# Routing stage: later shared units in three split passes, one-hot rows built eight at a time, first block's rows fetched inside the stage

### What is the reference?

```python
def swiglu(x, w_gate, w_up, w_down):
    return (silu(x @ w_gate) * (x @ w_up)) @ w_down
...
x = x + g1 * mix
h = rms_norm(x) * (1 + sc2) + sh2
hf = h.reshape(b * t, d)
top_idx, top_w = route(hf, w_router, router_bias)      # 64 experts, 8 per token
ffn = swiglu(hf, w_sh_gate, w_sh_up, w_sh_down) + routed_experts(hf, top_idx, top_w, ...)
x = x + g2 * ffn
...
def routed_experts(h, top_idx, top_w, w_gate, w_up, w_down):
    # pairs (token, expert) sorted by expert, padded to blocks of 128 rows of one expert
    # per block: rows gathered, swiglu with that expert's weights (1024 -> 256 -> 1024),
    # times the weight, added to the tokens' rows
```

### Which lines change?

Units 2 to 7 take fp32r operands in two parts each, in three passes (high by high, high by low, low by high), in place of one plain fp32 product. ScalarE writes the high parts, GpSimd the low parts; the low part of the weights takes the place of the raw weights, so it waits for unit 1. Eighteen one-hot products follow each of units 2 to 5, none units 6 and 7. VectorE writes eight `hp` rows with one compare; `hc` stays one at a time. `place_x` is made as soon as the last one-hot product is done; then GpSimd gathers the rows of block 0 into a buffer that it cleared before. The silus of units 6 and 7 come last. The stage of the experts gathers block 1 alone.

```diff
-        EACH = NT * TOPK // (len(units) - 2)
+        EACH = NT * TOPK // (len(units) - 4)
...
                         else:
                             pe.wait_ge(sh_done, q - 1)
-                        for half, v in enumerate((wg, wu)):
-                            for k in range(KT):
-                                last = pe.matmul(ph(q)[:, half, 0:CH], v[:, k, f * P:(f + 1) * P], h2T[:, k, c * CH:(c + 1) * CH],
-                                                 start=(k == 0), stop=(k == KT - 1))
+                            pe.wait_ge(sx_lo, c)
+                            pe.wait_ge(sw_lo, 2 * f + 2)
+                            for half in range(2):
+                                for k in range(KT):
+                                    for pw, px in PASSES:
+                                        last = pe.matmul(ph(q)[:, half, 0:CH], sh_w[half][pw][:, k, f * P:(f + 1) * P],
+                                                         x_split[px][:, k, (c - 1) * CH:c * CH],
+                                                         start=(k == 0 and (pw, px) == PASSES[0]), stop=(k == KT - 1 and (pw, px) == PASSES[-1]))
...
-                        for n in range((q - 2) * EACH, (q - 1) * EACH):
+                        for n in range((q - 2) * EACH, min((q - 1) * EACH, NT * TOPK)):
...
+                    def shared_x_hi(c):
+                        act.copy(x_split[0][:, :, (c - 1) * CH:c * CH], h2T[:, :, c * CH:(c + 1) * CH]).then_inc(sx_hi, 1)
                     sigmoid(NT - 2)
+                    act.wait_ge(mixed, NT)
+                    shared_x_hi(1)
                     gate(0)
                     evac(NT - 1)
                     sigmoid(NT - 1)
-                    for q in range(1, len(units)):
+                    act.wait_ge(h2_ready, NT)
+                    act.wait_ge(sh_loaded, 32)
+                    for half, v in enumerate((wg, wu)):
+                        act.copy(sh_w[half][0], v[:, :, :]).then_inc(sw_hi, 1)
+                    gate(1)
+                    shared_x_hi(2)
+                    act.wait_ge(t_ev, NT)
+                    shared_x_hi(3)
+                    for q in range(2, len(units)):
                         gate(q)
...
+                @block.gpsimd
+                def _(pool):
+                    def shared_x_lo(c):
+                        to = x_split[1][:, :, (c - 1) * CH:c * CH]
+                        pool.wait_ge(lg, min((c + 1) * CH // P + 1, NT))
+                        pool.wait_ge(sx_hi, c)
+                        pool.tensor_tensor(to, h2T[:, :, c * CH:(c + 1) * CH],
+                                           x_split[0][:, :, (c - 1) * CH:c * CH].bitcast(F32), ALU.subtract).then_inc(sx_lo, 1)
+                    def shared_w_lo(f):
+                        cols = slice(f * P, (f + 1) * P)
+                        for half, v in enumerate((wg, wu)):
+                            pool.tensor_tensor(sh_w[half][1][:, :, cols], v[:, :, cols], sh_w[half][0][:, :, cols].bitcast(F32),
+                                               ALU.subtract).then_inc(sw_lo, 1)
+                    shared_x_lo(1)
...
+                    pool.memset(first_rows, 0.0).then_inc(cleared, 1)
+                    pool.wait_ge(sw_hi, 2)
+                    pool.wait_ge(sh_prod, 2)
+                    for f in range(NF):
+                        shared_w_lo(f)
+                    for c in range(2, NCH):
+                        shared_x_lo(c)
...
+                    pool.wait_ge(places, 1)
+                    pool.indirect_dma_start(first_rows, None, self.h2_rows, bass.IndirectOffsetOnAxis(ap=place_x[:, 0:1], axis=0),
+                                            bounds_check=TOK - 1, oob_is_err=False).then_inc(self.rows_gathered[0], 16)
...
                     def one_hot(n):
-                        if n >= RING:
-                            dve.wait_ge(hot_used, n - RING + 1)
-                        dve.tensor_scalar(hp[:, n % RING, :], con[:, C_IP:C_IP + P], lof[:, n:n + 1], None, ALU.is_equal)
+                        if n % TOPK == 0:
+                            if n >= RING:
+                                dve.wait_ge(hot_used, n + TOPK - RING)
+                            dve.tensor_tensor(hp[:, n % RING:n % RING + TOPK, :], con[:, C_IP:C_IP + P].unsqueeze(1).to_broadcast([P, TOPK, P]),
+                                              lof[:, n:n + TOPK].unsqueeze(2).to_broadcast([P, TOPK, P]), ALU.is_equal)
                         dve.tensor_scalar(hc[:, n % RING, :], con[:, C_IC:C_IC + NCOL], hif[:, n:n + 1],
                                           con[:, C_VAL + n:C_VAL + n + 1], ALU.is_equal, ALU.mult).then_inc(hot, 1)
...
+                    dve.wait_ge(hot_used, NT * TOPK)
+                    link(dve.tensor_copy(tabf[:, :], ptb[:, :]))
...
+                    dve.tensor_copy(place_x[:, :], tabf[:, :]).then_inc(places, 1)
                     dve.wait_ge(eb_done, 1)
...
-                    silu(len(units) - 1)
-                    dve.wait_ge(hot_used, NT * TOPK)
-                    link(dve.tensor_copy(tabf[:, :], ptb[:, :]))
...
-                    link(dve.tensor_copy(place_x[:, :], tabf[:, :]))
+                    for q in range(len(units) - 2, len(units)):
+                        silu(q)
...
-                    for o in range(2):
-                        index(ixx[o], o)
-                        pool.memset(xr[o][:, :], 0.0).then_inc(filled, 1)
-                        pool.wait_ge(idx, 1 + o)
-                        pool.wait_ge(filled, 1 + o)
-                        gather(o)
+                    index(ixx[1], 1)
+                    pool.memset(xr[1][:, :], 0.0).then_inc(filled, 1)
+                    pool.wait_ge(idx, 1)
+                    pool.wait_ge(filled, 1)
+                    gather(1)
+                    pool.sem_inc(idx, 1)
```

More of the change, by code:

```diff
@@ L215, in build @@
             self.wqkv = self.alias("wqkv_r", [P, 2, KT, 512], F32R)
+            self.sb("ahead_of_rows", [P, SHARED])
+            self.first_rows = self.alias("ex_rows0", [P, D + NE], F32)
+            self.free("ahead_of_rows")
             early_late = self.sb("early_late", [P, NT * D])
@@ L244, in build @@
             self.cv_small = self.sb("cv_small", [P, 2, P])
-            self.mT = self.sb("mT", [P, KT, TOK])
+            self.mT_r, self.mT = self.both("mT", [P, KT, TOK])
             self.branch("at", C_GA, "w_attn_o", self.oT, self.oT_hi, self.oT_lo)
@@ L1235, in mix_and_route @@
         self.first_w = [self.kept_sem(f"ex_w{i}") for i in range(3)]
+        self.rows_gathered = [self.kept_sem(f"ex_rows_gathered{i}") for i in range(2)]
+        sx_hi, sx_lo, sw_hi, sw_lo, places, cleared = map(S, ("sh_x_hi", "sh_x_lo", "sh_w_hi", "sh_w_lo", "rt_places", "rt_cleared"))
         sh_down_loaded = S("sh_w_down")
@@ L1241, in mix_and_route @@
         RING = 16
-        one_hots = self.cT_lo[:, :, :].rearrange("p k n -> p (k n)")[:, 0:RING * (P + NCOL)].rearrange("p (i n) -> p i n", i=RING)
-        hp, hc = one_hots[:, :, 0:P], one_hots[:, :, P:P + NCOL]
+        third = self.cT_lo[:, :, :].rearrange("p k n -> p (k n)")
+        LATER = TOK - CH
+        x_split = (third[:, 0:KT * LATER].rearrange("p (k n) -> p k n", k=KT), self.mT_r[:, :, CH:TOK])
+        hc = third[:, KT * LATER:KT * LATER + RING * NCOL].rearrange("p (i n) -> p i n", i=RING)
+        sh_hi = self.h_lo[:, :, :].rearrange("p k n -> p (k n)")[:, 2 * PIECE:4 * PIECE].rearrange("p (a k n) -> p a k n", a=2, k=KT)
         m_hi, m_lo, w_hi, w_lo = map(S, ("mx_m_hi", "mx_m_lo", "mx_w_hi", "mx_w_lo"))
@@ L1275, in after_mix @@
                 return v
-            x2 = room(2, D).rearrange("p (t n) -> p t n", n=D)
+            x2_flat = room(2, D)
+            x2 = x2_flat.rearrange("p (t n) -> p t n", n=D)
+            first_rows = self.first_rows[:, :]
+            wg_at = NF * (TOK + D) + used[0]
+            wg_r = self.oT_lo[:, :, :].rearrange("p k n -> p (k n)")[:, wg_at:wg_at + KT * DSH].rearrange("p (k n) -> p k n", n=DSH)
             wg = room(KT, DSH).rearrange("p (k n) -> p k n", n=DSH)
@@ L1281, in mix_and_route @@
             wd = room(2, NE).rearrange("p (t n) -> p t n", n=NE)
+            wu_r = self.alias("sh_wu_r", [P, KT, DSH], F32R)
             wu = sb("sh_wu", [P, KT, DSH])
+            sh_w = ((sh_hi[:, 0], wg_r), (sh_hi[:, 1], wu_r))
             s_ = after_mix(2 * CH).rearrange("p (a n) -> p a n", n=CH)
             bc, x = self.mix_bc, self.mix_x
+            hp = self.alias("rt_hot", [P, RING, P], F32R)
             h2 = sb("mx_h2b", [P, 2, D])
@@ L1435, in unit @@
                             pe.wait_ge(sh_loaded, 32)
+                            for half, v in enumerate((wg, wu)):
+                                for k in range(KT):
+                                    last = pe.matmul(ph(q)[:, half, 0:CH], v[:, k, f * P:(f + 1) * P], h2T[:, k, c * CH:(c + 1) * CH],
+                                                     start=(k == 0), stop=(k == KT - 1))
                         else:
```

(58 more changed lines are left out.)

### What does the profiler show before the change?

How to read it: one execution, slowest core, us unless ns; L and a number is a source line. 1 busy time by engine, 2 the same in 40 slices (tenths; PEclk the granted TensorE clock), 3 DMA queues, 4 the chain that set the end, 5 groups by cost and what they waited for, 6 DMA issues and landing times. The chain is left out here.

```text
span 2284.9 us, 41685 instructions
## 1 busy us (share of the span) xinstructions
PE 2173.7 (95%) x11758; PEld 1854.8 (81%) x11759; DVE 1231.5 (54%) x2127; ACT 994.0 (44%) x1787; POOL 470.3 (21%) x532
## 2 busy tenths in 40 slices
PE   5999899999999989998988999999999999999888
PEld 2767668999999989997866888888887877888763
DVE  4633673111322331216767656577777767777766
ACT  3312894121111021113421556577676666667652
POOL 1300000000000000000001243445444443444430
PEclk8999899999999999999999999999999999999999
DMA  7360201112111101125321888899889989898976
GB/s 289 135 225 6 96 1 47 46 37 74 46 38 46 37 19 46 46 74 216 114 73 66 283 243 280 236 295 302 283 287 292 313 285 290 275 292 300 309 211 215
DMA packets 147262, 386.56 MB, mean 169 GB/s; under 512 B 21421, under 2 KB 85749, under 8 KB 122629
## 3 DMA queue, kind: packets, MB, share of 16 engines
q1 hardware_dynamic: 117220, 307.02, 37.2%
q0 software_dynamic: 29808, 78.05, 14.7%
q10 hardware_dynamic: 176, 0.75, 0.1%
HBM read 349.34 MB, written 70.07 MB: 184 GB/s over the span
## 5 line engine op out<-in xcount | busy, mean ns | idle before, releaser
L2113 DVE TENSOR_TENSOR ex_wgu_lo<-ex_stage_gu,ex_wgu_hi (+1 forms) x256 | 296.5, 1220 | 59.9 <-ACT ex_wgu_hi L2039 59.9
L1962 PE MATMUL ex_pgu<-ex_wgu_hi,ex_xT_hi 128*128 (+1 forms) x784 | 315.3, 402 | 5.6 <-DVE ex_xT_lo L2125 4.7
L1895 POOL COPY ex_index_gather<-place_x 128x1 int32 (+1 forms) x101 | 103.4, 1024 | 1013.8 <-issue 1013.8
L1962 PE MATMUL ex_pgu<-ex_wgu_hi,ex_xT_lo 128*128 (+1 forms) x784 | 308.3, 393 | 0.0
L1962 PE MATMUL ex_pgu<-ex_wgu_lo,ex_xT_hi 128*128 (+1 forms) x784 | 307.4, 392 | 0.0
L2039 ACT CAST ex_wgu_hi<-ex_stage_gu (+1 forms) x256 | 249.5, 1047 | 58.6 <-DMA ex_stage_gu<-in_w_exp_up 32.5
L1884 POOL DMA_INDIRECT sum_rows<-ex_y,ex_index_scatter x98 | 173.4, 1770 | 409.5 <-issue 287.6
L969 PE MATMUL cv_ph<-fourth_r,cv_split 128*128 128x352 f32 (+1 forms) x1152 | 222.8, 328 | 2.1 <-DVE cv_split L1015 2.1
L969 PEld LDWEIGHTS cv_ph<-fourth_r,cv_split 128*128 128x128 f32 x1152 | 196.9, 189 | 2.2 <-DVE cv_split L1015 2.2
L1962 PEld LDWEIGHTS ex_pgu<-ex_wgu_hi,ex_xT_hi 128*128 128x128 f32 x784 | 148.7, 190 | 36.9 <-issue 7.3
L1981 PE MATMUL ex_py<-ex_wdn_hi,ex_hT_hi 128*128 x392 | 165.0, 421 | 13.2 <-DVE ex_hT_lo L2138 13.2
(11 more groups left out here) (333 smaller groups left out, 4077.6 us busy)
## 6 DMA issues: line engine op xcount, KB each, us to landing
ex_stage_gu<-in_w_exp_gate SPq DMA_DIRECT2D x64, 1024.0 KB, 7.5
ex_stage_gu<-in_w_exp_up SPq DMA_DIRECT2D x64, 1024.0 KB, 10.7
ex_stage_dn<-in_w_exp_down SPq DMA_DIRECT2D x64, 1024.0 KB, 7.6
front_room<-in_w_ada SPq DMA_DIRECT2D x26, 512.0 KB, 5.5
w_ahead<-in_w_in SPq DMA_DIRECT2D x24, 512.0 KB, 3.9
third<-in_w_ada SPq DMA_DIRECT2D x16, 512.0 KB, 8.4
early_late<-in_w_in SPq DMA_DIRECT2D x16, 512.0 KB, 3.9
front_room<-in_w_in SPq DMA_DIRECT2D x3, 2048.0 KB, 12.4
```

Of the source, the lines that this page charges most:

```text
L1962: last = pe.matmul(pgu[:, :], xT[a][:, k, :], w, start=(k == 0 and (a, c) == PASSES[0]), stop=(k == KT - 1 and (a, c) == PASSES[-1]))
L2113: dve.tensor_tensor(gu_piece(1, slot, q), gu_raw(slot, q), gu_piece(0, slot, q).bitcast(F32), ALU.subtract).then_inc(gu_lo, 1)
```

### How fast was the old version?

| what | value |
|---|---|
| median of three runs | 2289.0 us (2284.86 to 2289.72) |
| profiled execution | 2286.66 us, span 2284.9 us |
| TensorE busy over the span | 2173.7 us (95%) |
| VectorE, ScalarE, GpSimd busy | 54%, 44%, 21% |
| 1189 to 1245 us (units 2 to 7 and one-hots) | TensorE 55.46, VectorE 45.76, ScalarE 2.39, GpSimd 0 us busy |
| 1245 to 1260 us (change of stages) | TensorE 3.62, VectorE 7.94, ScalarE 6.55, GpSimd 8.20 us busy |
| first gate product of the experts | 1258.43 us |
| VectorE subtraction of 128x1024 (L2113) | mean 1,220 ns |

### What was predicted before the run?

The prediction took a chain of TensorE and VectorE to bound the kernel around the change. A gain of 4.1 us against a loss of 3.7 left about 0.4 us net: 2288.5 us, range 2281 to 2295.

### What happened to the run time?

Slower: a run takes 0.75% more time than it did.

The kernel after the change took 2300.82 us (median of 8 runs, 2295.47 to 2314.49), the kernel before 2286.18 us (median of 8 on the same chips, 2281.33 to 2289.72): ratio 1.0075, 95% interval 1.0052 to 1.0097. It is slower by about 0.75%. The profiled execution took 2297.74 us, its span is 2295.7 us.

A forecast was written before the change was run, and what follows sets the result against it.

The forecast's parts named there:

- Unit 2 starts about 1 us later, for two GpSimd subtractions.: Ahead of unit 2: two GpSimd subtractions of 1024 columns, 2.65 us each, behind unit 1 delay unit 2 by about 1 us.
- Six units in three passes save about 6 us.: Units 2 to 7 on TensorE: split passes take an estimated 6.2 us per unit instead of 7.18, saving about 6 us.
- the way to be wrong: While VectorE builds the table: if GpSimd's subtractions slow it, the stage grows some 6 us more, time about 2295 us.
- The refills of the one-hot ring lose 9 us or more.: Behind units 2 to 5: TensorE waits for VectorE's refills, about 3.5 us, then some 2 us each; 9 us or more.
- The early fetch gives back 4.1 us of the 10.83.: Between stage and first gate product: fetch hidden under units 6 and 7, 6.4 us instead of 10.5, 4.1 us back.
- The blocks behind only shift.: Experts' blocks behind the stage: bound by TensorE and the scatter chain, they only shift in time.

### Why was the prediction wrong?

The main cause of the slowdown, by the stretches of the stage: GpSimd's subtractions stopped VectorE's short routing operations ahead of unit 2. In the change six VectorE operations that take about 0.2 us each took 1.57 to 4.80 us, each until a GpSimd subtraction ended, and TensorE waited: 20.44 us from the counting products to unit 2, against 4.65 us before. With the same subtractions added to the kernel before, into scratch, this stretch took 20.48 us and the kernel 2300.79 us, against 2300.82 us under the change and 2286.18 us before it. The second cause is the refilling of the one-hot ring, 10.1 us. Either of them alone raised the median by 13 to 16 us: with the units back in plain fp32, and so without any subtraction, but with the ring and the early fetch of the change, the kernel still took 2299.39 us. So the order of the two rests on the stretches (15.8 and 10.1 us), not on the times.

The prediction said no change (2288.5 us, 2281 to 2295); 2300.82 us were measured. Its steps:

- *Unit 2 starts about 1 us later, for two GpSimd subtractions.* This step failed. It counted what unit 2 waits for by itself, the low parts, and not what the subtractions do to the engine that it also waits for. Measured: 15.8 us later. The prediction named the effect as the way to be wrong, but priced it at 6 us and put it on the table that VectorE builds behind unit 2; it fell on the chain ahead of unit 2, where nothing hides it. The trace of the kernel before had the rows to suspect it by: the chain ahead of unit 2 is a row of short operations, most of them on SBUF, a GpSimd subtraction of 1024 columns lasts 2.65 us there, and the change has four of that width and two of more than twice the width behind unit 1. The Trainium skill says in "SBUF — State Buffer", section "SBUF: two separate sides", that VectorE and GpSimd share a port pair as an exclusive lock for a whole instruction, taken by VectorE's operations in a two-port mode or, against a GpSimd operation that reads SBUF, with two SBUF inputs. The trace agrees in what it shows: the ends match to 0.1 us, and an operation with a PSUM input took its normal 0.27 us under a running subtraction; the mode of an operation is not in it. With each subtraction cut into eight the waits shrank to 0.2 to 0.3 us and the stretch to 7.0 us, so it is the length of the GpSimd instruction that a VectorE operation waits for.

- *Six units in three passes save about 6 us.* The rate was right and the saving did not arrive: the six units took 44.41 us, against 45.07 before. At the full clock a unit takes 6.06 us (unit 5), close to the 6.2 estimated. Against plain units with the ring as the change has it, 51.04 us, the saving of 6.6 us is there, but with this ring plain units too take 6.0 us longer than before, and that eats it: behind the waits TensorE often ran at the lower of its levels. By stretches of TensorE in the profile after (busy times of the engines with instruction counts, granted clock, then DMA):

```profile
1223.60:1229.30 5.70, 5.70 (x26) 5.70 (x27) 4.45 (x14) 0.00 (x0) 0.00 (x0) 0.50 0.55 184
1229.50:1232.30 2.80, 2.80 (x24) 2.80 (x23) 0.00 (x0) 0.00 (x0) 0.00 (x0) 1.00 0.00 0
...
1248.50:1254.50 6.00, 6.00 (x49) 6.00 (x50) 3.53 (x11) 0.00 (x0) 0.00 (x0) 1.00 0.00 0
```

  The granted clock is 0.50, that is 1.2 GHz, over the first 5.7 us of unit 3, behind two waits of 1.06 and 1.73 us among the one-hot products, and 1.00, 2.4 GHz, in the rest of unit 3 and in unit 5. The sum took the full rate for all six units. The lower level cost 2.3 us in unit 2 (8.37 us, against 6.06), 2.7 in unit 3 (8.73), 1.5 in unit 4 (7.51) and 1.6 in units 6 and 7 (13.74 together). With the units back in plain fp32 and the rows still by eight, units 3 and 4 took 9.55 and 8.87 us, where the full rate is 7.18; with the `hp` rows one at a time the waits ahead of units 4 and 5 shrank to 0.15 us and these two ran in 7.18 us each, as before the change. The waits are not the whole of it: unit 5 of the change ran at 1.00 behind waits of 0.69 and 0.75 us, as long as those ahead of unit 4, which began at the lower level. What tells these two apart is open.

- *The refills of the one-hot ring lose 9 us or more.* This held: the one-hot stretches took 20.99 us, against 10.87 before. What it means was not drawn out: the group of eight must find eight free places in a ring of sixteen, so VectorE, which stood idle for up to 5 us, could not build ahead. With plain units and one row at a time the three stretches behind units 3, 4 and 5 fell from between 4.3 and 5.0 us to 2.88 us each, eighteen per unit as in the change, and the kernel took 2288.4 us, against 2299.4 with groups of eight. The stretch behind unit 2 stayed at 6.88 us, against 3.24 before the change; no run tried fewer products there.

- *The early fetch gives back 4.1 us of the 10.83.* This held: 4.5 us, from the end of the stage's last product to the first gate product (13.35 us before, 8.87 after). The next thing waited for is the split of the first expert's weights.

- *The blocks behind only shift.* Open. From the counting products to the first gate product the change took 20.8 us more, and the median grew by 14.6. In eight profiles the experts' loop took from 948.6 to 965.1 us with the same code, the least in the change; whether some of the loss is given back there or this is its usual spread, these runs do not tell.

Together: 15.8 for the waits behind GpSimd, 10.1 for the ring, 0.7 saved by the units and 4.5 by the fetch make the 20.8 us. With the low parts on VectorE and `hp` rows one at a time, the three passes and the early fetch kept, the kernel took 2288.42 us, the same as before within 0.3%.

### What carries over to other kernels?

Before giving GpSimd work "in its idle time", look at what VectorE does in that stretch: a chain of short VectorE operations on SBUF (the on-chip memory) that another engine waits for can pay up to a whole GpSimd instruction at each link, until GpSimd has done. Here six links paid 15.8 us of the 18.9 us for which GpSimd worked. Put the work on the waiting engine if it is short there (1.21 us on VectorE against 2.35 us on GpSimd per 1024 columns). Cutting it into pieces moved the waits on to the next operations of VectorE and made GpSimd's work longer, 27.5 us. And an instruction that writes eight ring places at once needs all eight free, so a ring of sixteen is then a ring of two.

### What did the runs show of the hardware that was not expected?

- In the change the six waiting operations of VectorE end with the six GpSimd instructions one by one, so one of them got through at each change of instruction; three TENSOR_SCALAR and two TENSOR_REDUCE operations with results one column wide (0.15 to 0.21 us) ran freely in between.
- TensorE's granted clock stayed at 0.50 for 5.7 us of gapless matmuls in unit 3 after waits of 1.06 and 1.73 us among the products just before it. Waits of 0.69 and 0.75 us stood ahead of unit 4, whose first 3.2 us ran at 0.51, and ahead of unit 5, which ran at 1.00.
- Two fp32 subtractions of 2176 columns on GpSimd took 9.50 us, 4.75 us each, and four of 1024 about 2.35 us each; the six early in the kernel before averaged 2.65 us. The Trainium skill, "GPSIMD Engine Reference", section "3.1 Elementwise — side-by-side cycle accounting", has 4497 ns for an add of 2048 columns, which agrees with the 4.75 us for 2176.
